# Low-part score products of two maps on half the rows each, issued in pairs, and a second buffer for the second map

### Which function is being tuned?

```python
def diff_attention(q, k, v, lam, lam_init, subln_g):        # 4 heads, two maps (c) a head, HEAD_DIM 64
    ...
    def block(args):
        qi, i = args                                        # 128 queries
        s = jnp.einsum('bqhcd,bkhcd->bhcqk', qi, k).astype(jnp.float32) * scale
        ...
        p = jax.nn.softmax(s - slopes * dist, axis=-1)
        a = p[:, :, 0] - lam * p[:, :, 1]
        return jnp.einsum('bhqk,bkhe->bqhe', a.astype(v.dtype), v)
    ...

def sliding_window_attention(q, k, v, sink):                # 8 heads, 2 of keys, 3 tiles of keys a query tile
    ...
    s = jnp.einsum('bnqkgd,bnskd->bnkgqs', qb, kb).astype(jnp.float32) * scale
    ...
    s = jnp.where(valid[:, None, None], s - slopes * dist, -1e30)
    ...
    p = jax.nn.softmax(jnp.concatenate([s, sink_col], axis=-1), axis=-1)[..., :-1]
    o = jnp.einsum('bnkgqs,bnskd->bnqkgd', p.astype(v.dtype), vb)

def trunk(x, ...):
    ...
        oa = diff_attention(qa, ka, va.reshape(B, T, H_A, 2 * HEAD_DIM), lam, lam_init, subln_g_a[l])
        ob = neighbourhood_attention(qb, kb, vb.reshape(B, T, H_B, HEAD_DIM), rpb_b[l])
        oc = sliding_window_attention(qc, kc, vc.reshape(B, T, KV_C, HEAD_DIM), sink_c[l])
    ...
```

### What was edited?

In each step TensorE now computes the scores of both maps of a unit for the same chunk of keys: first the two products of high queries with high and low keys, 128 rows each, then the products of low queries with high keys alone, on 64 partitions, map 0 on the lower and map 1 on the upper half, in alternation. The product of the low parts is left out. For this, the second map's keys are loaded with the high part on the upper half. Two chunks of scores are made in the pieces 0 and 2 of a step, none in 1 and 3. VectorE's order changes with it, the second map's probabilities get a second buffer, and the sync queue waits for other counts before it refills a map's buffers. The first head of the slide stage and its distances get buffers of their own, loaded at the end of the grid stage's queue.

```diff
@@ -697,12 +697,14 @@
                     head_sums(m - 2)
 
 
-def load_head(sp, t, kind, row, c, q_row, q_hi, q_lo, k, done):
+def load_head(sp, t, kind, row, c, q_row, q_hi, q_lo, k, done, high_at=0):
+
 
     rows = slice(c * HD, (c + 1) * HD)
     if k is not None:
         for part in range(2):
-            sp.dma_start(k[part * HD:(part + 1) * HD, :].bitcast(F32), t[kind][row, part, rows, :]).then_inc(done, 16)
+            place = (high_at + part) % 2
+            sp.dma_start(k[place * HD:(place + 1) * HD, :].bitcast(F32), t[kind][row, part, rows, :]).then_inc(done, 16)
     q_rows = slice(q_row[1] * HD, (q_row[1] + 1) * HD)
     for part, q in enumerate((q_hi, q_lo)):
         for half in range(2):
@@ -716,7 +718,7 @@
     def load(sp, m):
         a, c = divmod(m, 2)
         s = m % len(k)
-        load_head(sp, t, "k_a", a, c, (a, c), q_hi[s], q_lo[s], k[s], map_in[s])
+        load_head(sp, t, "k_a", a, c, (a, c), q_hi[s], q_lo[s], k[s], map_in[s], c)
 
     return k, q_hi, q_lo, map_in, load
 
@@ -748,7 +750,7 @@
         pool = Pool(nc, ctx, "aa", const["sems"])
         v = [pool.sb(f"v{s}", [P, KEYS_A, P]) for s in range(2)]
         dist = [near[:]] + [pool.sb(f"dist{i}", [P, keys])[:] for i in range(1, OWN)]
-        prob = [[pool.sb(f"prob{c}{s}", [P, keys]) for s in range((3, 1)[c])] for c in range(2)]
+        prob = [[pool.sb(f"prob{c}{s}", [P, keys]) for s in range((3, 2)[c])] for c in range(2)]
         stat = [pool.sb(f"stat{s}", [P, 12]) for s in range(2)]
         tick = pool.sb("tick", [P, 2])
         turned = [pool.sb(f"turned{s}", [P, KEYS_A, P]) for s in range(2)]
@@ -774,7 +776,7 @@
                     if m >= n_map:
 
                         last_a, last_c = divmod(m - n_map, 2)
-                        sp.wait_ge(scored, (OWN * (last_a + 1) - 1) * per_unit + (last_c + 1) * n_chunk)
+                        sp.wait_ge(scored, OWN * (last_a + 1) * per_unit - 1 + last_c)
                     if m >= 2:
                         load_map(sp, m)
                     else:
@@ -809,12 +811,12 @@
         def _(dve):
             def scores_of(u, c, j):
                 p, st = prob[c][u % len(prob[c])], stat[u % 2]
-                n = u * per_unit + c * n_chunk + j
+                n = u * per_unit + 2 * j + c
                 dve.wait_ge(scored, n + 1)
                 if c == 0 and u >= 3:
                     dve.wait_ge(turn_done, (u - 2) * groups)
-                if c == 1 and u >= 1:
-                    dve.wait_ge(mapped, u)
+                if c == 1 and u >= 2:
+                    dve.wait_ge(mapped, u - 1)
 
                 dve.memset(tick[:, n % 2:n % 2 + 1], 0.0)
                 cols = slice(j * chunk, (j + 1) * chunk)
@@ -824,7 +826,7 @@
 
             def maximum(u, c):
                 st = stat[u % 2]
-                dve.wait_ge(masked, u * per_unit + (c + 1) * n_chunk)
+                dve.wait_ge(masked, (u + 1) * per_unit - 1 + c)
                 dve.tensor_reduce(st[:, 4 + c:5 + c], st[:, 2 * c:2 * c + n_chunk], axis=AX.X, op=ALU.max,
                                   negate=True).then_inc(max_ready, 1)
 
@@ -836,25 +838,24 @@
                 dve.tensor_tensor(st[:, 10:11], st[:, 9:10], const["neg_lam"][:], ALU.mult).then_inc(factor1, 1)
                 dve.wait_ge(factor1, n)
                 dve.wait_ge(scaled0, n)
-                dve.scalar_tensor_tensor(prob[0][u % 3][:], prob[1][0][:], st[:, 10:11], prob[0][u % 3][:],
+                dve.scalar_tensor_tensor(prob[0][u % 3][:], prob[1][u % 2][:], st[:, 10:11], prob[0][u % 3][:],
                                          ALU.mult, ALU.add).then_inc(mapped, 1)
 
             for u in range(units + 1):
                 if u < units:
                     if u < OWN:
                         dve.wait_ge(dist_in[u], 16)
-                    for j in range(n_chunk):
-                        scores_of(u, 0, j)
-                    maximum(u, 0)
+                    scores_of(u, 0, 0)
+                    scores_of(u, 1, 0)
                 if u:
                     combine(u - 1)
                 if u < units:
-                    scores_of(u, 1, 0)
+                    scores_of(u, 0, 1)
+                    maximum(u, 0)
+                    scores_of(u, 1, 1)
+                    maximum(u, 1)
                     dve.wait_ge(exp_done, 2 * u + 1)
                     dve.reciprocal(stat[u % 2][:, 8:9], stat[u % 2][:, 6:7]).then_inc(inv0, 1)
-                    for j in range(1, n_chunk):
-                        scores_of(u, 1, j)
-                    maximum(u, 1)
 
         @block.scalar
         def _(act):
@@ -907,22 +908,29 @@
         @block.tensor
         def _(pe):
             def scores(u, j):
+
+
                 a, i = u // OWN, u % OWN
-                n = u * per_unit + j
-                c, at = j // n_chunk, (j % n_chunk) * chunk
-                m = 2 * a + c
-                s = m % n_map
-                if i == 0 and j % n_chunk == 0:
-                    pe.wait_ge(map_in[s], 16 * 6 * (m // n_map + 1))
-                if n >= 2:
-                    pe.wait_ge(masked, n - 1)
+                n = u * per_unit + 2 * j
                 rows = slice(i * P, (i + 1) * P)
+                for c in range(2):
+                    m = 2 * a + c
+                    s = m % n_map
+                    if i == 0 and j == 0:
+                        pe.wait_ge(map_in[s], 16 * 6 * (m // n_map + 1))
+                    if n:
+                        pe.wait_ge(masked, n - 1 + c)
+                    for b in range(0, chunk, 512):
+                        cols = slice(j * chunk + b, j * chunk + b + 512)
+                        pe.matmul(score[c][:, b:b + 512], q_hi[s][:, rows], k[s][:, cols], start=True, stop=False)
                 for b in range(0, chunk, 512):
-                    cols = slice(at + b, at + b + 512)
-                    pe.matmul(score[n % 2][:, b:b + 512], q_hi[s][:, rows], k[s][:, cols], start=True, stop=False)
-                    last = pe.matmul(score[n % 2][:, b:b + 512], q_lo[s][:, rows], k[s][:, cols],
-                                     start=False, stop=True)
-                last.then_inc(scored, 1)
+                    cols = slice(j * chunk + b, j * chunk + b + 512)
+                    for c in range(2):
+                        s, high = (2 * a + c) % n_map, slice(c * HD, (c + 1) * HD)
+                        last = pe.matmul(score[c][:, b:b + 512], q_lo[s][high, rows], k[s][high, cols],
+                                         start=False, stop=True)
+                        if b + 512 == chunk:
+                            last.then_inc(scored, 1)
 
             def turn_maps(u, n):
                 gid = u * groups + n
@@ -949,8 +957,8 @@
 
             for step in range(steps):
                 for n in range(4):
-                    if step < units:
-                        scores(step, n)
+                    if step < units and n % 2 == 0:
+                        scores(step, n // 2)
                     for j, which in pieces[4 * step + n]:
                         if which[0] == 0 and j > jobs[0]:
                             pe.wait_ge(taken, j - jobs[0])
...
@@ stage_attend_window @@
+        if first:
+            k[0], q_hi[0], q_lo[0] = first
...
-            if not ahead:
-                load_one(0)
             table["load"](sp, 0, masked)
             table["load"](sp, 1, masked)
             load_v(0)
...
                 table["load"](sp, u, masked)
+            if after:
+                after(sp)
...
@@ stage_attend_slide: dist, dist_in and the first head's operands come from the caller @@
...
@@ -1620,10 +1623,21 @@
         o_b = keep.sb("o_b", [P, H_B // 2, TQ])
         g = gate_tiles("g", range(SLIDE_FROM - N_ZJ))
         place = lambda j: z[Z_EARLY + j] if j < N_ZJ else g[j - N_ZJ]
-        stage_attend_grid(nc, t, const, h, ring, place, range(GRID_FROM, SLIDE_FROM), near, bias_in, space_r, first_in, o_b)
+        slide_first = (keep.sb("slide_k", [P, KEYS_C * P], F32R)[:], keep.sb("slide_q_hi", [P, TQ], F32R)[:],
+                       keep.sb("slide_q_lo", [P, TQ], F32R)[:])
+        slide_dist = keep.sb("slide_dist", [P, OWN, SEE_C * P])
+        slide_in, slide_dist_in = keep.sem("slide_in"), keep.sem("slide_dist_in")
+
+        def load_slide(sp):
+            load_head(sp, t, "k_c", 0, 0, (8, 0), slide_first[1], slide_first[2], slide_first[0], slide_in)
+            sp.dma_start(slide_dist[:], t["dist_c"]).then_inc(slide_dist_in, 16)
+
+        stage_attend_grid(nc, t, const, h, ring, place, range(GRID_FROM, SLIDE_FROM), near, bias_in, space_r, first_in,
+                          load_slide, o_b)
         g += gate_tiles("g", range(SLIDE_FROM - N_ZJ, N_G))
         o_c = keep.sb("o_c", [P, H_C // 2, TQ])
-        stage_attend_slide(nc, t, const, h, ring, place, range(SLIDE_FROM, MERGE_FROM), space_r, o_c)
+        stage_attend_slide(nc, t, const, h, ring, place, range(SLIDE_FROM, MERGE_FROM), space_r,
```

(20 more changed lines are left out.)

### What does the profiler show before the change?

How to read it: one execution, slowest core, us unless ns; L and a number is a source line. 1 busy time by engine, 2 the same in 40 slices (tenths; PEclk the granted TensorE clock), 3 DMA queues, 4 the chain that set the end, 5 groups by cost and what they waited for, 6 DMA issues and landing times. The chain is left out here.

```text
span 877.7 us, 13169 instructions; the slowest of 8 cores (864.1 to 877.7 us)
## 1 busy us (share of the span) xinstructions
PE 816.8 (93%) x4906; PEld 770.1 (88%) x4906; DVE 483.1 (55%) x896; ACT 414.0 (47%) x794; POOL 304.8 (35%) x170
## 2 busy tenths in 40 slices
PE   5999999899999999997799999898979998999986
PEld 3788789899999999996688888788979998999985
DVE  3555522128888789873676765034515553936721
ACT  4544331034444455544565665255636667673420
POOL 4100040125245266463544334120013333556751
PEclk9999999999999999999899999999989999999998
DMA  6353334124354355569958360499547222324543
GB/s 194 117 166 120 108 97 153 45 73 136 108 165 131 112 171 158 162 206 283 238 139 191 80 166 25 107 275 256 156 121 192 72 73 73 108 76 129 162 130 117
DMA packets 64945, 122.72 MB, mean 140 GB/s; under 512 B 7281, under 2 KB 40305, under 8 KB 63474
## 3 DMA queue, kind: packets, MB, share of 16 engines
q1 hardware_dynamic: 61570, 109.82, 44.7%
q10 hardware_dynamic: 3312, 12.06, 4.8%
HBM read 96.49 MB, written 25.36 MB: 139 GB/s over the span
## 5 line engine op out<-in xcount | busy, mean ns | idle before, releaser
L1012 POOL TENSOR_TENSOR keep_turns<-keep_x,keep_turns 128x1024 fp32r<-128x1024 f32 (+1 forms) x43 | 90.0, 2095 | 163.1 <-ACT keep_turns L1005 163.1
L664 DVE RECIPROCAL qk_qk<-qk_qk 128x384 f32<-128x384 f32 (+3 forms) x47 | 113.4, 2413 | 18.4 <-ACT qk_qk L621 18.4
L502 POOL TENSOR_TENSOR early_lo<-keep_x,early_hi 128x1024 fp32r<-128x1024 f32 x25 | 60.0, 2399 | 75.4 <-ACT early_hi L498 75.4
L587 POOL TENSOR_TENSOR qk_qk_lo<-qk_qk,qk_qk_hi 128x384 fp32r<-128x384 f32 (+3 forms) x47 | 46.0, 979 | 82.2 <-ACT qk_qk_hi L629 78.3
L692 PE MATMUL qk_acc<-keep_turns,early_hi 128*128 128x416 f32 (+2 forms) x208 | 68.1, 327 | 3.7 <-PEq L135 3.7
L803 POOL TENSOR_TENSOR aa_prob<-aa_prob,aa_stat 128x2048 f32<-128x2048 f32 x12 | 43.2, 3601 | 76.6 <-DVE aa_stat L854 76.6
L693 PE MATMUL qk_acc<-early_kv_lo,early_hi 128*128 128x416 f32 (+2 forms) x208 | 68.0, 327 | 0.0
L694 PE MATMUL qk_acc<-keep_turns,early_lo 128*128 128x416 f32 (+2 forms) x208 | 68.0, 327 | 0.0
L692 PE MATMUL qk_acc<-keep_q_hi,early_hi 128*128 128x384 f32 x200 | 67.1, 336 | 0.2
L693 PE MATMUL qk_acc<-keep_q_lo,early_hi 128*128 128x384 f32 x200 | 66.9, 334 | 0.0
L694 PE MATMUL qk_acc<-keep_q_hi,early_lo 128*128 128x384 f32 x200 | 66.8, 334 | 0.0
(11 more groups left out here) (195 smaller groups left out, 2225.4 us busy)
## 6 DMA issues: line engine op xcount, KB each, us to landing
keep_x<-in_w_qk SPq DMA_DIRECT2D x25, 512.0 KB, 4.8
keep_turns<-q SPq DMA_DIRECT2D x96, 96.0 KB, 6.6
keep_turns<-k_a SPq DMA_DIRECT2D x16, 512.0 KB, 7.8
keep_x<-in_w_mrg ACTq DMA_DIRECT2D x15, 512.0 KB, 3.8
keep_x<-in_x SPq DMA_DIRECT2D x12, 512.0 KB, 3.9
keep_x<-in_w_mrg SPq DMA_DIRECT2D x12, 512.0 KB, 3.9
keep_near<-in_bias_b SPq DMA_DIRECT2D x15, 320.0 KB, 8.2
v_a<-val_v_out SPq DMA_DIRECT2D x16, 256.0 KB, 2.6
```

The lines of the kernel that those rows point to most:

```text
L502: pool_e.tensor_tensor(w_lo[n % n_w], w_raw[n % 2], w_hi[n % n_w].bitcast(F32), ALU.subtract).then_inc(w_low, 1)
L587: pool_e.tensor_tensor(qk_lo[m % 2][:, 0:w], qk[m % 2][:, 0:w], qk_hi[m % 2][:, 0:w].bitcast(F32), ALU.subtract).then_inc(lo_ready, 1)
L664: dve.reciprocal(r[:, 0:w], r[:, 0:w]).then_inc(inv_ready, 1)
L1012: pool_e.tensor_tensor(w_lo[j % n][:, 0:ks, :], raw[j % n][:, 0:ks, :], w_hi[j % n][:, 0:ks, :].bitcast(F32), ALU.subtract).then_inc(w_low, 1)
```

### What were the times without the change?

| what | value |
|---|---|
| time, median of 3 runs (lowest to highest) | 880.27 us (878.35 to 892.32) |
| the profiled execution: time, span of the slowest core (7) | 879.53 us, 877.7 us |
| TensorE matmul busy | 816.8 us (93%) |
| VectorE, ScalarE, GpSimd busy | 483.1, 414.0, 304.8 us |
| core 7's granted TensorE clock (mean over the span) | 0.981 |
| first attention, scores on TensorE | first 403.5, last 537.1 us |
| 415 to 427 us: TensorE busy, granted clock | 8.48 of 12 us, 0.75 |
| 451 to 463 us: TensorE busy, granted clock | 12.00 of 12 us, 1.00 |
| 625 to 660 us (end of grid, start of slide): TensorE busy, clock | 29.68 of 35 us, 0.90 |
| masked sum and maximum of one chunk on VectorE, mean | 1222 ns |
| exponential of one map on ScalarE, mean, and reading its sum | 2005 ns, 192 ns |
| loads of a map: keys (512 KB), queries (96 KB), median to landing | 7.8 us, 6.6 us |

### What happened to the run time?

The edit cost 2.2% of the run time.

The changed kernel takes 899.62 us (median of 10, 898.16 to 933.15) against 880.4 us (median of 10): 2.2% slower, ratio 1.0224 with a 95% interval of 1.0204 to 1.0243. The largest values on either side are disturbed executions, which the ratio leaves out. The profiled execution spans 898.4 us on its slowest core, core 1.

A forecast was written before the change was run, and what follows sets the result against it. TensorE itself was taken as the limit in the first attention, with a step of 11.13 us and no idle time. Terms -8 - 6 + 15 = +1 gave 881 us, 868 to 896, with 0.79 for within 2%.

The forecast's parts named there:

- the late refill: First attention, three changes of head: TensorE waits about 4 us for the next head's second map; 5 us each, 15 in all.
- the slide's early load: Slide stage's first scores: loading ahead removes a 3.74 us wait and the low clock behind it, about 6 us gained.
- the pairs: First attention: low products on different row halves run together, 4 slots (0.92 us) saved per step, 11 us, counted as 8.
- the start: First attention's first step: waiting for its second map, named only in the slower case, with no term in the sum.
- the sentence on the slower end: Whole kernel: halves don't run together, first step waits, each head change costs 8 us: about 900 us; over 2% slower, 0.13.
- The loop beside TensorE: First attention, one combine to the next: 9.8 us plus handing over, about TensorE's 10.2, so 8 us counted, not 11.

### Why was the prediction wrong?

Forecast: 881 us (868 to 896), no change beyond 2%. Measured: 899.62 us against 880.4, ratio 1.0224. The main cause of the slowdown is the late refill: TensorE wants the next head's second map at the head's first products, and its buffer comes free only about 4 us before, while its load takes 9 to 10 us to land. With that refill alone moved forward by half a step (5.5 us) the kernel took 879.2 us, 20.4 us less, and that is more than the whole loss of 19.2 us.

The forecast added up to +1 us, and +19.2 were measured. By the runs this miss of 18.2 us splits so: the slide's early load came out as forecast (-6.0 against -6); the late refill cost 20.4 against 15; all the rest of the change, the pairs, the order and the start, gave +4.9 against -8. So most of the miss, 12.9 us, lies in the last: the gain of the pairs wasn't there, and the price of the start had been put at nothing.

- **The refill at each change of head, forecast at 5 us, 15 in all: right in its mechanism, too small.** Three stalls were named, about 4 us of waiting each and a low clock behind. In the trace of core 7 the waits are 2.7, 5.4 and 5.2 us, 13.3 in all, and with the work at low clock the three changes of head cost 6.0, 8.0 and 7.8 us; of the 6.0, 2.7 us stayed when the refill was moved forward. The chip gives 20.4 us. Two sizes were off. The load was to land 8 us after its start, though the forecast's own rows (issues that hold the queue for 3.56 us, and 6.6 us from issue to landing) add up to about 10; at the second change it took 9.75 (479.96 to 489.71). And behind each wait 1 us was counted for the low clock, where 8.0 less 5.4 is 2.6.
- **The pairs of half-row products, forecast at 0.92 us a step, counted as 8 us of gain: this step failed.** The rule was that two products on different halves of the rows run together and take one slot, so four of 16 slots go. They do run together: both products of a pair begin at 483.47 (core 7, refill moved forward). But a pair takes 0.33 us and not one slot of 0.23; what sets the 0.33 isn't shown. Four low products shrank from 0.91 to 0.66 us, not to 0.46, and the weight loads at both ends of the pairs no longer hid under a product, which took back 0.19 of the 0.25. What is left is 0.12 us a step in this place, and 0.07 on average over six steps. With the low products put back on all 128 rows, the kernel with the refill moved forward took 879.8 us instead of 879.2, no difference.
- **The start: missing from the sum.** It was named only in the sentence on the slower end (no gain from the pairs, a wait in the first step, 8 us a change of head: about 900 us). Its number came out, though the products of a pair do run together. In the new order the first unit also needs both maps at once: the first masked sum came 7.0 us later on core 7 (412.5 against 405.5). Even with the refill moved forward, the stretch from the first scores to the third combine took 46.1 us (401.1 to 447.18), against 37.0 before (403.5 to 440.53). Of this, 4.9 us are TensorE's wait for the second map's queries. Loading both maps together took that wait away and made the first attention start later, with no gain (880.5 us). Beside it stand TensorE's waits for VectorE's masked sums, 8.9 us against 4.8 before (5.6 with the slide's early load alone). The two longest come right behind two combines that took 4.38 and 4.43 us on VectorE instead of 2.35. No run took the start apart further. The timeline of TensorE with the refill moved forward, core 7:

```profile
426.42 2.56 PE L938 MATMUL aa_score<-keep_turns 128*128 128x512 f32 x4 [3.83 <-DVE aa_stat L834]
...
440.69 1.19 PE L938 MATMUL aa_score<-keep_turns 128*128 128x512 f32 x2 [3.58 <-DVE aa_stat L834]
```

- **The loop beside TensorE (combine, masked sum, exponential, reciprocal, scaling, combine), forecast to eat part of the gain: not borne out.** Between changes of head TensorE was busy for 28.00 of 28 us, so it set the step itself. Had the pairs gained as much as forecast, the loop might still have set the step; no run shows that.
- **A gain that I didn't forecast:** steps away from the start and the changes of head went from 11.65 to 11.10 us with the refill moved forward, though the pairs account for 0.12 at most; with all 128 rows they were 11.17 (471.12 to 538.12, six steps). So it is nearly all the order's doing. Before, TensorE wasn't busy all the time: it stood in every second step, where its products with the values wait 0.41 us for ScalarE to take an earlier output. From 463.83 to 533.73 it was busy for 68.25 of 69.90 us, and in the new order, on all 128 rows, for 67.00 of 67.00. The forecast had taken one interval of 11.13 us for the step, and one without idle time; every second one is 12.17. The windows of before (behind the length of the stretch the busy time of TensorE's matmuls; the third value from the end is the granted clock):

```profile
451.00:463.00 12.00, 12.00 (x85) 11.29 (x84) 8.80 (x20) 6.53 (x9) 3.60 (x1) 1.00 0.16 46
463.00:475.00 12.00, 11.45 (x77) 10.11 (x76) 7.74 (x19) 7.74 (x11) 5.99 (x2) 1.00 0.98 216
```

- **The slide's early load, forecast at 6 us: right.** By itself it made the kernel before 6 us faster (874.4 us, ratio 0.9922, 0.9887 to 0.9957).

So against the kernel before with the slide's early load alone (874.4 us), the rest of the change cost 4.9 us with the refill moved forward (879.2) and 25.3 us with the late refill (899.6). On core 7 the first attention got 7.5 us longer even with the refill moved forward (166.7 us against 159.2): 10.1 us more up to the third combine (46.1 against 36.0) and 2.6 us less from there to the grid stage. The forecast's -8 stood in this place.

On such pairs the Trainium skill says, in "TensorE: Matmul & The Clock Gate", Part 3, The mechanism, that matmuls on different row groups run at once, and that a weight load is pulled ahead of running matmuls where it goes to other row groups or to the background weight buffer; its list of what overlaps names differing row groups as the only case. The trace agrees with the list at the change from 128 rows to 64 and back (the weight load starts with its own product, 0.36 us behind the end of the load before it). For 128-row weights the background buffer fits and the list doesn't: here their loads ran under 128-row products (a load at 483.96, its product at 484.19), and the measurement decides. The same part, Measured speedup vs the span model, puts the span of a pack at one product and some 4 ns for each further one. The trace agrees that the two products of a pair begin together (483.47), but the next work starts 0.33 us behind a pair, and 0.23 us behind a single 128-row product, so by the measurement a pair costs more than one slot.

### What carries over to other kernels?

When an order of work is changed, write down for each buffer when it now comes free and when its next content is wanted, and compare the difference with the time that a load takes from issue to landing: at the second change of head here it was 4.3 us against 9.75 (free at 479.96, wanted at 484.30, landed at 489.71), and three such refills decided the result. Two buffers that are wanted together need the lead for both, at the start as well. A saving on TensorE that mixes products of different row counts has to be priced with the weight loads at its edges, in the stream where it will stand.

### What did the runs show that I had not expected?

- VectorE's combine took 4.39 us instead of 2.35 where it fell beside a subtraction on GpSimd. The timelines of both engines, the changed kernel, core 7:

```profile
424.39 2.39 POOL L1020 TENSOR_TENSOR keep_turns<-keep_x,keep_turns 128x1024 fp32r<-128x1024 f32 x1
```

```profile
424.54 4.39 DVE L841 SCALAR_TENSOR_TENSOR aa_prob<-aa_prob,aa_stat 128x2048 f32<-128x2048 f32 x1
```

The combine ends at 428.93, which is 2.15 us behind the end of GpSimd's operation at 426.78: as if it had stood for nearly all of it. The new order brings the two together in the first two units (424.54 and 438.68), and TensorE's two longest waits for VectorE in the slow start come right behind them. The Trainium skill says in "SBUF — State Buffer", Who interferes with whom, that a VectorE instruction with two SBUF inputs contends with a GpSimd instruction that reads SBUF; the trace agrees, with 2.04 us.

- The grid stage took 83.7 us before and 77.5 after on core 7, with the same work. It took 77.8 and 82.4 us in the two kernels that differ only in the low products of the first attention, and 77.5 with the slide's early load alone. Within one execution of the kernel before it took from 77.7 us (core 3) to 84.4 (core 0). In the trace of before VectorE waited there for 9.4 us on the bias tables (5.7 and 3.7), in that of after not at all; on cores 3 and 0 before, these waits were 0.2 and 11.6 us. So these 6 us differ from core to core and from one execution to the next, and no part of the change is credited with them.
